# A hybrid decoder step on one core: load order of the last eight experts, 32-row bias tiles, and the end of the kernel

## What was changed

It has three parts. From expert 24 on, w2 of the next expert is issued ahead of w1 of the next but one (at expert 24 itself the two are interleaved). The selection matrix becomes 32 rows by 64 columns, the rows of b1 are laid out in four strips of 32 partitions, and each of the four bias matmuls reads a strip of its own in place of all 128 rows. At both ends of the kernel ACT first runs a Sqrt on one column of ones; at the end the sum over the pair of row halves moves ahead of the last accumulation, and Sqrt takes the scale and the epsilon itself, where DVE had computed them before.

```diff
--- before.py
+++ after.py
@@ -56,7 +56,8 @@
 C_S1 = C_PAD + NT
 C_S2 = C_S1 + 1
 C_SG = C_S2 + 1
-C_N = C_SG + G
+C_E32 = C_SG + G
+C_N = C_E32 + E
 C_SEL = C_N
 C_PAIR = C_SEL + 3 * P
 C_ALL = C_PAIR + P
@@ -73,6 +74,7 @@
 GROUPS = [(0, 4, 128, 0, 7), (1, 4, 128, 512, 1), (0, 4, 256, 1024, 3), (1, 4, 256, 2048, 5),
           (0, 2, 192, 3072, 0), (1, 2, 192, 3584, 2)]
 GATE, LIN, MIX = 0, 1, 2
+SWITCH = 24
 
 
 def tables():
@@ -96,6 +98,7 @@
     half = p // SLOTS
     c[:, C_S1] = SKIP
     c[:, C_S2] = half - 2
+    c[:, C_E32:C_E32 + E] = p[:, None] % E == np.arange(E)[None, :]
     c[:, C_SEL:C_SEL + 2 * P] = np.arange(2 * P)[None, :] + 1
     late = np.tile(np.arange(SLOTS) + 2 * P + 1, 2)[None, :]
     c[:, C_SEL + 2 * P:C_SEL + 3 * P] = np.where(p[:, None] // SLOTS == p[None, :] // SLOTS, late, -1)
@@ -202,6 +205,7 @@
         small = sb("small", [P, 160])
         ssq, var, std, rstd = (small[:, 3 * n:3 * n + 3] for n in range(4))
         sinks8 = small[:, 136:144]
+        idle, eps = small[:, 152:153], small[:, 153:154]
         picked = small[:, 144:152].rearrange("p (h g) -> p h g", h=2)
         mx, nm, sd, rs, den = (small[:, 16 + 24 * n:40 + 24 * n].rearrange("p (g r) -> p g r", g=6) for n in range(5))
         cnt_i = sb("cnt_i", [1, 2 * E + 1], I32)
@@ -242,7 +246,7 @@
         swi = XTf[:, 512:1024]
         act_h = XTf[:, 1024:1536]
         hT = XTf[:, 1536:2048].rearrange("p (s h t) -> p s h t", s=4, h=2)
-        sel = XTf[:, 2048:2304].rearrange("p (q s) -> p q s", q=4)
+        sel = XTf[:, 2048:2112]
         back = XTf[:, 2688:3072]
 
         fin = WA[:, 0:3072].rearrange("p (i n) -> p i n", i=NT)
@@ -283,7 +287,7 @@
         sel_ready, y_ready, back_ready, combined = sem("sel_ready"), sem("y_ready"), sem("back_ready"), sem("combined")
         b1_in, vstep, turn, b2_in = (sem(n) for n in ("b1_in", "vstep", "turn", "b2_in"))
         turned, acc_done, pair_done = sem("turned"), sem("acc_done"), sem("pair_done")
-        fssq, fvar, fstd, y_ok = sem("fssq"), sem("fvar"), sem("fstd"), sem("y_ok")
+        fssq, fstd, y_ok = sem("fssq"), sem("fstd"), sem("y_ok")
 
         w1_v = w1.rearrange("l e (c p k) n -> p (l e) c (k n)", p=P, k=2)
         w2_v = w2.rearrange("l e (c p k) n -> p (l e) c (k n)", p=P, k=4)
@@ -371,7 +375,8 @@
             sp.dma_start(rw[:, :, :].rearrange("p (c k) e -> p c (k e)", k=2),
                          router_w[0].rearrange("(c p k) e -> p c (k e)", p=P, k=2)).then_inc(late_in, 16)
             sp.dma_start(rb[:, :], router_b[0].partition_broadcast(P)).then_inc(late_in, 16)
-            sp.dma_start(b1q[:, :], b1[0].rearrange("e (q n) -> (e q) n", n=512)).then_inc(b1_in, 16)
+            for q in range(4):
+                sp.dma_start(b1q[E * q:E * q + E, :], b1[0, :, 512 * q:512 * q + 512]).then_inc(b1_in, 16)
             load_w1(sp, 0, 0, range(2))
             sp.dma_start(wout[:, G:KD, :], w_out[0, 512:1024, :].rearrange("(j p) n -> p j n", p=P)).then_inc(wout2_in, 16)
 
@@ -412,7 +417,7 @@
                     .then_inc(tail_in, 16)
             sp.dma_start(M1[:, 1536:2048], consts[:, C_SEL:C_ALL]).then_inc(tail_in, 16)
             sp.wait_ge(S["tab_ok"], 5)
-            with sp.Fori(0, E // 2 - 2) as i:
+            with sp.Fori(0, SWITCH // 2) as i:
                 for u in range(2):
 
                     end = sp.value_load(cnt_i[0:1, bass.ds(2 * i + (E + u + 1), 1)], min_val=1, max_val=MAXB - 2)
@@ -422,22 +427,15 @@
                     for c in range(2):
                         sp.wait_ge(w2_used[c], end)
                         load_w2(sp, 2 * i + u + 1, [c])
-            for e in range(E - 4, E - 1):
+            for e in range(SWITCH, E - 1):
                 end = sp.value_load(cnt_i[0:1, E + e + 1:E + e + 2], min_val=1, max_val=MAXB - 2)
-                if e < E - 2:
-                    for c in range(2):
+                order = [(1, 0), (2, 0), (1, 1), (2, 1), (1, 2), (1, 3)] if e == SWITCH else \
+                    [(2, 0), (2, 1), (1, 0), (1, 1), (1, 2), (1, 3)] if e < E - 2 else [(2, 0), (2, 1)]
+                for w, c in order:
+                    if w == 1:
                         sp.wait_ge(w1_used[c], end)
                         load_w1(sp, e % 2, e + 2, [c])
-                if e == E - 3:
-                    for c in range(2):
-                        sp.wait_ge(w2_used[c], end)
-                        load_w2(sp, e + 1, [c])
-                if e < E - 2:
-                    for c in range(2, 4):
-                        sp.wait_ge(w1_used[c], end)
-                        load_w1(sp, e % 2, e + 2, [c])
-                if e in (E - 4, E - 2):
-                    for c in range(2):
+                    else:
                         sp.wait_ge(w2_used[c], end)
                         load_w2(sp, e + 1, [c])
 
@@ -462,11 +460,13 @@
 
             act.dma_start(C[:, :], consts[:, 0:C_N]).then_inc(consts_in, 16)
 
+            act.wait_ge(consts_in, 16)
+            act.activation(idle, ones[:, 0:1], ACT.Sqrt)
             for i in range(NT):
                 if i == 0:
                     act.wait_ge(x_in, 32)
                 if i == 2:
-                    act.wait_ge(S["pads"], 1)
+                    act.wait_ge(S["pads"], 2)
                 act.activation(XTf[:, 0:1024], X[:, i, :], ACT.Square, accum_out=ssq[:, i:i + 1]).then_inc(S["ssq_ok"], 1)
                 act.wait_ge(S["ssq_ok"], i + 1)
             act.wait_ge(S["var_ok"], 1)
@@ -597,17 +597,17 @@
                 act.wait_ge(w2_used[1], m + 1)
                 act.copy(ysb, PS[:, MIX, :]).then_inc(y_ready, 1)
 
+            act.activation(idle, ones[:, 0:1], ACT.Sqrt)
             act.wait_ge(acc_done, 1)
             act.activation(junk[:, 2, 0:512], PS[:, LATE, :], ACT.Square, accum_out=ssq[:, 2:3]).then_inc(fssq, 1)
+            act.wait_ge(pair_done, 1)
+            act.activation(std[:, 2:3], PS[:, GATE, 0:1], ACT.Sqrt, scale=1.0 / D, bias=eps).then_inc(fstd, 1)
             for i in range(2):
                 act.wait_ge(acc_done, i + 2)
                 act.activation(junk[:, i, :].rearrange("p (h n) -> p h n", h=2), PS[:, OB[i][0]:OB[i][0] + 2, :], ACT.Square,
                                accum_out=ssq[:, i:i + 1]).then_inc(fssq, 1)
-                act.wait_ge(fvar, i + 1)
-                t = (2, 0)[i]
-                act.activation(std[:, t:t + 1], var[:, t:t + 1], ACT.Sqrt).then_inc(fstd, 1)
-            act.wait_ge(fvar, NT)
-            act.activation(std[:, 1:2], var[:, 1:2], ACT.Sqrt).then_inc(fstd, 1)
+                act.wait_ge(fssq, i + 2)
+                act.activation(std[:, i:i + 1], ssq[:, i:i + 1], ACT.Sqrt, scale=1.0 / D, bias=eps).then_inc(fstd, 1)
 
         @block.tensor
         def _(pe):
@@ -853,7 +853,7 @@
 
             pe.wait_ge(wout_in, 32)
             pe.wait_ge(late_in, 32)
-            pe.wait_ge(b1_in, 16)
+            pe.wait_ge(b1_in, 16 * 4)
             pe.wait_ge(S["o_ok"], 4)
             for i in range(NT):
                 if i < 2:
@@ -915,7 +915,8 @@
 
                         for s in range(2):
                             for n in range(2):
-                                mm(PS[64 * n:64 * n + 64, s, :], sel[:, 2 * s + n, :], b1q[:, :], start=True, stop=False)
+                                rows32 = slice(E * (2 * s + n), E * (2 * s + n) + E)
+                                mm(PS[64 * n:64 * n + 64, s, :], sel[rows32, :], b1q[rows32, :], start=True, stop=False)
                         for c in range(4):
                             pe.wait_ge(w1_in[u][c], 16 * i + 16)
                             for k in range(2):
@@ -955,11 +956,12 @@
             total = pe.value_load(cnt_i[0:1, 2 * E:2 * E + 1], min_val=E, max_val=MAXB - 2)
             pe.wait_ge(y_ready, total + 1)
             pe.wait_ge(back_ready, total + 1)
+            pe.wait_ge(tail_in, 16 * 4)
             for i in (2, 0, 1):
                 combine([i]).then_inc(acc_done, 1)
-            pe.wait_ge(tail_in, 16 * 4)
-            pe.wait_ge(fssq, 1)
-            mm(PS[:, GATE, 0:1], pair, ssq[:, 2:3], start=True, stop=True).then_inc(pair_done, 1)
+                if i == 0:
+                    pe.wait_ge(fssq, 1)
+                    mm(PS[:, GATE, 0:1], pair, ssq[:, 2:3], start=True, stop=True).then_inc(pair_done, 1)
 
         @block.vector
         def _(dve):
@@ -973,6 +975,7 @@
                 dve.wait_ge(S["vec"], step[0])
 
             v.memset(X[64:128, 2, :], 0.0).then_inc(S["pads"], 1)
+            v.memset(eps, EPS).then_inc(S["pads"], 1)
             v.memset(aP[:, :, 0:CTX], 0.0).then_inc(S["pad_ok"], 1)
 
             dve.wait_ge(S["ssq_ok"], NT)
@@ -1208,7 +1211,7 @@
             gain_x()
             dve.wait_ge(tail_in, 16 * 4)
             with dve.Fori(0, E) as e:
-                v.tensor_copy(sel, bc(C[:, bass.ds(4 * e + C_ID, 4)], SLOTS)).then_inc(sel_ready, 1)
+                v.tensor_copy(sel, C[:, bass.ds(e + C_E32, 1)].to_broadcast([P, SLOTS])).then_inc(sel_ready, 1)
```

(6 more changed lines are left out.)

## The program it belongs to

```python
def clamped_swiglu(h):
    x_glu = jnp.minimum(h[..., :D_FF], SWIGLU_LIMIT)
    x_lin = jnp.clip(h[..., D_FF:], -SWIGLU_LIMIT, SWIGLU_LIMIT)
    return x_glu * jax.nn.sigmoid(SWIGLU_ALPHA * x_glu) * (x_lin + 1.0)

def moe(x, router_w, router_b, w1, b1, w2, b2):
    ...
    def run_block(args):
        tok, e = args
        h = x_pad[tok] @ w1[e] + b1[e]      # w1[e]: 1024 x 2048, w2[e]: 1024 x 1024, float32
        return clamped_swiglu(h) @ w2[e] + b2[e]
    ...

y_prompt = rms_norm(xp, final_norm_g)
y_sample = rms_norm(xs, final_norm_g)
```

## Where the time went without the edit

| what | value |
|---|---|
| median of 3 runs | 1197.25 us (1196.84 to 1197.47) |
| the profiled execution | 1195.7 us, span 1193.9 us |
| PE busy | 1078.5 us (90%) |
| weight queue (q1) | 421.10 MB, 84.9% of the 16 DMA engines |
| chain of waits that ended last | PE 48%, DMA 41%, DVE 8% |
| DMA in most 30 us slices from the 9th on | 425 to 429 GB/s, share 9 or more tenths |

### Profiler output for the unedited kernel

One profiled execution on the slowest core, in us unless ns is written; L12 is line 12 of the kernel. 1 busy time (PEld: TensorE's weight loads), 2 busy tenths in 40 slices (PEclk: granted clock), 3 DMA queues, 4 the chain that ended last, 5 costly groups with the idle time before them and its releaser, 6 DMA issues.

```text
span 1193.9 us, 13476 instructions
## 1 busy us (share of the span) xinstructions
PE 1078.5 (90%) x4855; PEld 428.3 (36%) x4856; DVE 281.6 (24%) x648; ACT 184.7 (15%) x373; POOL 92.6 (8%) x133
## 2 busy tenths in 40 slices
PE   5983898999999999999999998899989998999996
PEld 4752445333333333333333333333333333333332
DVE  2997713411112111111111111111111111111112
ACT  3550611011111111111111111111111111111112
POOL 0690000000000000000000000000000000000000
PEclk9996888799999999999999999999999999999999
DMA  9800945199999996999999999999999999999981
GB/s 313 310 28 0 294 160 233 64 384 428 427 427 427 427 428 244 428 425 427 429 427 427 428 427 427 427 428 428 428 426 428 427 427 429 428 428 425 428 358 44
DMA packets 43979, 429.84 MB, mean 360 GB/s; under 512 B 6191, under 2 KB 13767, under 8 KB 19364
## 3 DMA queue, kind: packets, MB, share of 16 engines
q1 hardware_dynamic: 40492, 421.10, 84.9%
q0 software_dynamic: 3328, 8.17, 1.8%
q10 hardware_dynamic: 144, 0.38, 0.1%
HBM read 430.29 MB, written 4.62 MB: 364 GB/s over the span
## 4 chain that ended last, share of the span: by engine, by line
PE 48%; DMA 41%; DVE 8%; ACT 1%; issue 1%; SPq 0%; DVEq 0%; ACTq 0%
DMA W<-in_w_dram 41%; PE PS L926 16%; PE PS L947 15%; DVE WA L1017 3%; DVE WA L1014 3%; PE PS L811 3%; PE PS L649 2%; PE PS L918 2%; PE PS L682 1%; PE PS L645 1%; PE PS L638 1%; DMA WA<-in_state_conv_dram 1%; PE PS L620 1%; PE PS L632 1%; PE PS L867 1%
## 5 line engine op out<-in xcount | busy, mean ns | idle before, releaser
L947 PE MATMUL PS<-W,XT 128*64 128x512 f32 x1056 | 249.2, 615 | 51.4 <-DMA W<-in_w_dram 47.6
L926 PE MATMUL PS<-WB,X 128*64 128x512 f32 x1088 | 236.3, 592 | 0.0
L926 PE MATMUL PS<-WA,X 128*64 128x512 f32 x1024 | 222.4, 592 | 0.0
L1217 DVE TENSOR_SCALAR X<-PS 128x512 f32<-128x512 f32 x33 | 22.8, 691 | 607.1 <-PE PS L926 607.1
L947 PEld LDWEIGHTS PS<-W,XT 128*64 128x64 f32 x1056 | 74.7, 140 | 179.1 <-issue 122.9
L926 PEld LDWEIGHTS PS<-WB,X 128*64 128x64 f32 x1088 | 78.1, 137 | 155.3 <-issue 155.3
L926 PEld LDWEIGHTS PS<-WA,X 128*64 128x64 f32 x1024 | 73.5, 137 | 146.7 <-issue 146.7
L591 ACT ACTIVATE X<-X 128x512 f32<-128x512 f32 x33 | 20.8, 630 | 482.0 <-DVE X L1217 482.0
L1333 POOL COPY gcol<-stab 128x1 uint32 x33 | 6.0, 182 | 879.9 <-PE PS L638 879.9
L1204 DVE TENSOR_TENSOR X<-PS,par 128x512 f32<-128x512 f32 x34 | 23.5, 691 | 198.5 <-PE PS L638 198.5
L649 PE MATMUL PS<-XT 64*128 64x512 f32 x272 | 67.6, 615 | 0.0
(11 more groups left out here) (242 smaller groups left out, 657.8 us busy)
## 6 DMA issues: line engine op xcount, KB each, us to landing
WA<-in_w_dram SPq DMA_DIRECT2D x64, 2048.0 KB, 25.8
WB<-in_w_dram SPq DMA_DIRECT2D x64, 2048.0 KB, 25.2
W<-in_w_dram SPq DMA_DIRECT2D x64, 2048.0 KB, 24.7
WB<-in_w_in_dram SPq DMA_DIRECT2D x5, 1024.0 KB, 12.0
WB<-in_w_in_dram SPq DMA_DIRECT2D x1, 2048.0 KB, 14.7
W<-in_w_out_dram SPq DMA_DIRECT2D x1, 2048.0 KB, 18.4
W<-in_w_out_dram SPq DMA_DIRECT2D x2, 1024.0 KB, 9.8
h_rows<-M POOLq DMA_DIRECT2D x3, 512.0 KB, 7.5
```

Of the source, the lines that this page charges most:

```text
L926: last = mm(PS[64 * n:64 * n + 64, s, :], xTe[:, o:o + SLOTS], w1buf[u][:, c, q:q + 512], start=False, stop=(c == 3 and k == 1))
L947: last = mm(PS[64 * n:64 * n + 64, MIX, :], hT[:, s, h, :], w2buf[:, 4 * h + s, 512 * n:512 * n + 512], start=(s == 0 and h == 0), stop=(s ...
```

## Timing with the edit

Change in run time: -1.3%.

The changed kernel takes 1181.64 us (median of 4 runs, 1180.56 to 1183.22) where the kernel before takes 1197.05 (4 runs, 1195.79 to 1197.47). The ratio is 0.987 with a 95% interval of 0.9857 to 0.9883: 15.6 us faster (14.0 to 17.1). The forecast was 1181.0 us.

A forecast was written before the change was run, and what follows sets the result against it. The prediction took the weight transfers (DMA) as the bound; order 12.7, queue -0.3, bias 2.3, end 1.2 and start 0.3 sum to 16.2 us gained, forecast 1181.0 us, range 1178.5 to 1185.0.

The forecast's parts named there:

- The size of that term: Load order from expert 24 on: last w1 chunk of expert 31 at about 1153.4 us, end at 1181.2, 12.7 us earlier.
- the later of two bounds: From the switch at expert 24: PE alone would allow about 14.5 us, the transfers 12.7, so DMA still bounds.
- The queue at the switch: At expert 25: a thin margin of the load queue may cost 0.3 us.
- The feared case: w2 waits for its single buffer, 2.3 us idle transfer for each of seven experts, 1197 us; within 0.2% given 0.02.
- The bias: Bias matmuls of each block: quarter-row tiles overlap and halve the eight matmuls to 0.9 us.
- Where the bias counts: Where transfers wait for PE: twice at the expert of two blocks, once at the first expert; 2.3 us gained.
- The end of the kernel: At the end the 1.28 us table load leaves the path; reordered ACT work gives 1.2 us net.
- The start: At the start of the kernel the change may give 0.3 us.

## Afterwards

### Why the prediction was right, and which terms were off

**The main cause.** The weight transfers set the pace of the experts, 30.06 us for each against 27.12 of PE, and the old order kept them 8 MB ahead of PE: w1 of the next but one expert came before w2 of the next. At the end such a lead is worth nothing: after the last wait on a load (at 1123.3 us) PE still had 70.6 us of work. The new order delivers in the order of use, and after the last wait (at 1154.5) there are 26.1. With this reordering alone the kernel took 1185.63 us against 1198.04, ratio 0.9902, 11.7 us (9.9 to 13.5) of the 15.6.

**The size of that term** was forecast as 12.7 us, from one more period of transfers (1153.4 us for the last w1 chunk) and 27.8 us of work behind it. The kernel with the order alone showed 1154.1 and 28.0. The forecast took the later of two bounds, the transfers or PE from the switch on. Both exist: switched at expert 28 the kernel gained 2.3 us and at 26 8.4, with PE on the chain to the end; at 24 11.7 and at 20 12.3, with a wait for w1 of expert 31 as the last load. A lead can be spent only as fast as PE outruns the transfers, about 2.9 us for each expert, and only once.

**The queue at the switch** was put at a cost of 0.3 us, without a working. The prediction saw that w2, now ahead in an in-order queue, must wait for its single buffer while the transfers run low. They lost more than that: 403 GB/s in place of 428 from 990 to 1020 us is 1.75 us. The w1 loads behind w2, whose buffer is free, are held up as well and issue 4.6 us later still. That this is what drains the transfers is read from the issue times, and was not tried by itself. Nor does the whole 1.75 us show at the end: the last w1 chunk landed 0.7 us behind the forecast's 1153.4 with the order alone and 1.1 behind it in the whole change, and the starts of single profiles scatter by as much. The feared case, the same at each of seven experts, did not come: the stretches behind it are at 427 to 429 GB/s. There the queue issues an expert's 12 MB every 26.57 us (w2 at 1001.06, 1027.63 and 1054.19 us) and the transfers take 30.06 for them, so loads pile up and the queue can't run dry.

**The bias** was sized too large for one block and right as a mechanism. Tiles of a quarter of the rows were forecast to halve the eight matmuls, to about 0.9 us, and three blocks to give 2.3, which is 0.77 for each. On the chain they take 1.02 in place of 1.72, and the w1 matmuls behind them 13.88 in place of 13.73, so a block became 0.55 us shorter. The Trainium skill ("TensorEngine Tiling (Array Packing)", Theoretical Speedup) allows a factor of up to 4 for a contraction of at most 32 rows; here it was 1.7. Its Key Properties say that a change of the tiling mode drains the engine; the 0.15 us more behind the bias would fit that, but no run here isolates it.

**Where the bias counts.** 0.55 us in each of 33 blocks would be 18 us, and the bias tiles alone gave 2.9 us (1.6 to 4.1), as most blocks only wait longer for their weights. The forecast counted the first block and both blocks of the one expert that has two. That was one too many: in the kernel before, the first of those two waits for its w2 until 452.93 us, behind its bias, and the loads that wait for PE come out 0.57 us sooner with the bias tiles alone (221.29 us after the first such load in place of 221.86), one block's saving. With the bias tiles alone the last two experts count as well, four blocks or 2.2 us in all. In the whole change they don't, since PE waits there for w1 of expert 31: that leaves about 1.1 us of the 2.3 forecast. PE was 90% busy before, and still not what most of the time hung on.

**The end of the kernel** was forecast at 1.2 us and gave 1.9 in the trace (10.7 us from the last w2 matmul to the end where it was 12.6), 1.7 (0.6 to 2.8) when timed alone. Counted from the last w2 matmul's end, the first wide square starts 0.46 us later than before (3.35 us in place of 2.89), but the last scaling starts 1.84 earlier (6.40 in place of 8.24). The table load is 1.28 of this. The forecast gave nothing for the rest, 0.56: before, DVE computed the scale and the epsilon of the second wide square (at 1187.84 us) ahead of the first wide scaling (1188.13) in its program, so that scaling waited for both squares; after, it follows the first root (ACT at 1174.38, scaling at 1174.90), while ACT still squares the second. For the load itself the Trainium skill ("ScalarE: Activation LUTs", What ACT_TABLE_LOAD costs) has about 1283 ns, and the trace agrees with 1.28 us. The page adds a drain of about 1380 ns for each switch to another set; no such time shows here, where before the change ACT ends at 1185.28, loads from 1185.30 to 1186.58 and runs the root at 1186.60.

**The start** was forecast at 0.3 us. The second table load is gone and the root comes 1.2 us earlier, but PE's first work there begins at 14.09 us after and 13.93 before, behind a transfer. Nothing was gained there that a trace shows.

**The sum.** Measured alone the three parts give 11.7 + 2.9 + 1.7 = 16.3 us; less 1.1 for the bias of the last two experts, which the new order hides, 15.2 against 15.6 (14.0 to 17.1) measured and 16.2 forecast. The gain forecast for the order (12.7 less 0.3), the bias and the start was too large and that for the end too small, so it is in part luck that forecast and measured time lie 0.6 us apart. The sum leaves 1.8 us for the bias where the traces point to 1.1; the intervals of the parts, 1 to 2 us each way, are wider than such differences.

### What to carry to other kernels

Where transfers bound a loop and run ahead through a double buffer, look at how much work stands behind the last load: the lead is a cost that is paid at the end, and loads in the order of use give it back, if the switch is early enough for the faster engine to catch up and no earlier gives more. Take the later of the two bounds, and check what the in-order queue holds at the moment of the switch: a load that waits for a single buffer also holds those that could go. A saving on the busiest engine is worth its time only in the blocks where that engine, and not the transfers, releases the next step.

### What the runs showed of the hardware

Matmuls of 32 rows by 64 columns overlap: eight of 512 columns each took 1.02 us on the chain, against 1.72 for eight of 128 rows by 64 columns, though one alone lasts about 0.6 us in both (0.64 and 0.59). That is less than twice as fast for a quarter of the rows, and the group behind them took 0.15 us longer in each block.

When PE is done sooner it waits longer for its weights, and here it more often came back at a lower clock. In the kernel after, PE waits 2.81 us for w2 of expert 24; from 969 to 972 us its granted clock is then 0.5, the lower of its two levels, 1.2 GHz, and the first 16 w2 matmuls take 5.22 us where 16 take 3.65 at the full clock. The stretch around it (busy time of PE, PEld, DVE, ACT and POOL, then clock, DMA share, GB/s):

```profile
970.00:975.00 5.00, 5.00 (x20) 1.67 (x16) 0.00 (x0) 0.00 (x0) 0.00 (x0) 0.76 0.95 403
```

With the bias tiles alone the mean granted clock was 0.949 to 0.953 in all eight runs, against 0.959 to 0.963 in the 24 of the kernel before, and PE's busy time fell by 5.6 us (1078.5 to 1072.9) and not by 18. From 600 us on, 11 groups of 16 w2 matmuls on its chain of waits took over 5 us, against 5 in the kernel before. That the longer waits are the reason was not tried by itself.

The start scatters by itself: PE begins the L682 group (the input projection) at 20.52 us in the kernel before and at 21.82 after, but in the four kernels with the order alone, whose start is untouched, it begins at 20.97 to 21.91. A difference of 1.3 us in the first 22 us between two single profiles says nothing of a change made there.
